# Opening a transformer trunk by quarters of the channels instead of halves

**Profiler page.** How to read it: one execution, slowest core, us unless ns; L and a number is a source line. 1 busy time by engine, 2 the same in 40 slices (tenths; PEclk the granted TensorE clock), 3 DMA queues, 4 the chain that set the end, 5 groups by cost and what they waited for, 6 DMA issues and landing times.

```text
span 1049.9 us, 18381 instructions
## 1 busy us (share of the span) xinstructions
PE 1003.9 (96%) x7731; PEld 608.3 (58%) x7731; DVE 564.4 (54%) x1192; ACT 187.9 (18%) x394; POOL 40.3 (4%) x82
## 2 busy tenths in 40 slices
PE   7999999999999999999989999999999999999894
PEld 3688667667785444443348866765878544444321
DVE  4578795868786133352235779672758622333112
ACT  4031001210223122011131110132123311110102
POOL 2100100010000000000010010001000000000000
PEclk9999999999999999999999999999999999999897
DMA  9998946297976999999999894627875599999992
GB/s 316 384 384 289 313 162 242 71 315 286 390 303 222 421 384 420 421 421 420 421 399 368 289 334 164 220 73 265 315 273 213 202 421 419 422 419 421 421 419 79
DMA packets 91851, 333.88 MB, mean 318 GB/s; under 512 B 5724, under 2 KB 6027, under 8 KB 66933
## 3 DMA queue, kind: packets, MB, share of 16 engines
q1 hardware_dynamic: 87937, 323.56, 79.4%
q0 software_dynamic: 2944, 7.12, 2.3%
q10 hardware_dynamic: 884, 1.97, 0.6%
HBM read 329.47 MB, written 1.05 MB: 315 GB/s over the span
## 4 chain that ended last, share of the span: by engine, by line
PE 80%; DVE 9%; DMA 5%; issue 2%; SPq 1%; ACT 1%; DVEq 0%; ACTq 0%
PE bank L821 78%; DMA ring<-in_moe_w_dram 3%; DMA area<-in_moe_w_dram 2%; SPq L720 1%; PE bank L1324 1%; PE bank L1098 1%; DVE wide L1988 0%; DVE area L1984 0%; DVE wide L1782 0%; PE bank L1153 0%; DVE x L2204 0%; PE bank L872 0%; DVE area L2203 0%; DVE wide L1989 0%; DVE area L1987 0%
## 5 line engine op out<-in xcount | busy, mean ns | idle before, releaser
L821 PE MATMUL bank<-ring,hT 128*32 128x512 f32 (+3 forms) x1808 | 282.1, 551 | 4.9 <-DMA ring<-in_moe_w_dram 2.1
L821 PE MATMUL bank<-hT,ring 128*32 128x256 f32 (+1 forms) x2112 | 212.9, 380 | 0.7 <-DVE hT L1806 0.7
L821 PEld LDWEIGHTS bank<-ring,hT 128*32 128x32 f32 (+2 forms) x1808 | 120.7, 134 | 139.1 <-issue 133.9
L821 PEld LDWEIGHTS bank<-hT,ring 128*32 128x32 f32 (+1 forms) x2112 | 158.1, 132 | 53.5 <-issue 6.5
L821 PE MATMUL bank<-ring,area 128*32 128x512 f32 (+1 forms) x744 | 118.0, 566 | 2.3 <-DMA area<-in_moe_w_dram 1.3
L821 PE MATMUL bank<-area 32*64 32x64 f32 (+5 forms) x648 | 89.1, 363 | 0.0
L1782 DVE SCALAR_TENSOR_TENSOR area<-ring,wide,area 128x512 f32<-128x512 f32 x114 | 85.3, 748 | 2.7
L2412 DVE TENSOR_TENSOR area<-bank,area 128x512 f32<-128x512 f32 x14 | 9.7, 692 | 130.0 <-PE bank L821 130.0
L821 PE MATMUL bank<-wide,hT 128*32 128x512 f32 (+1 forms) x376 | 76.8, 584 | 0.0
L821 PEld LDWEIGHTS bank<-ring,area 128*32 128x32 f32 (+1 forms) x744 | 43.7, 120 | 55.2 <-issue 50.3
L821 PEld LDWEIGHTS bank<-area 32*64 32x64 f32 (+4 forms) x648 | 37.8, 145 | 45.6 <-issue 44.4
(11 more groups left out here) (299 smaller groups left out, 1087.6 us busy)
## 6 DMA issues: line engine op xcount, KB each, us to landing
ring<-in_moe_w_dram SPq DMA_DIRECT2D x136, 1024.0 KB, 15.4
ring<-in_w_ada_dram SPq DMA_DIRECT2D x24, 2048.0 KB, 14.2
ring<-in_w_in_dram SPq DMA_DIRECT2D x24, 2048.0 KB, 12.0
wide<-in_moe_w_dram SPq DMA_DIRECT2D x32, 1024.0 KB, 12.6
cst<-in_moe_w_dram SPq DMA_DIRECT2D x13, 1024.0 KB, 14.6
area<-in_moe_w_dram SPq DMA_DIRECT2D x11, 1024.0 KB, 14.4
ring<-in_w_out_dram SPq DMA_DIRECT2D x4, 2048.0 KB, 9.1
ring<-in_w_br_h_dram SPq DMA_DIRECT2D x4, 1536.0 KB, 6.5
```

The source lines that it names most:

```text
L821: return pe.matmul(dst, lhsT, rhs, start=start, stop=stop, skip_group_check=True)
```

**Timings so far.**

| what | value |
|---|---|
| median of three runs | 1052.62 us (1050.9 to 1054.17) |
| profiled execution, its own time | 1051.71 us |
| its span in the trace | 1049.9 us |
| TensorE matmul busy | 1003.9 us, 96% of the span |
| VectorE busy | 564.4 us, 54% |
| ScalarE busy | 187.9 us, 18% |
| share of TensorE in the chain that ended last | 80% (VectorE 9%, DMA 5%) |
| one step of a partial sum on VectorE (128x512) | 748 ns, 114 of them |
| mean rate of DMA over the span | 318 GB/s |

**Reference program.**

```python
c_act = silu(c)
for i in range(DEPTH):
    mod = c_act @ w_ada[i] + b_ada[i]                  # 6 x D
    sh1, sc1, g1, sh2, sc2, g2 = split(mod, 6)
    h = rms_norm(x, norm1_g[i]) * (1 + sc1) + sh1
    proj = h @ w_in[i]                                 # 8 blocks of 512 columns hold u, q, k, v; then the gates
    u_hy, q, k, v, gate_hy, gate_at = split(proj)
    # hyena: filters by three sine layers and decays, then a long convolution
    y_hy = hyena_mixer(u_hy, ...)
    y_at = dilated_attention_mixer(rope(q), rope(k), v)
    merged = sigmoid(gate_hy) * (y_hy @ w_br_h[i]) + sigmoid(gate_at) * (y_at @ w_br_a[i])
    x = x + g1 * (merged @ w_out[i])
    x = x + g2 * grouped_moe(rms_norm(x, norm2_g[i]) * (1 + sc2) + sh2, ...)
return rms_norm(x, final_g)
```

**Patch.** w_ada's shift and scale come in four blocks of 256 shift and 256 scale columns, and all four go through TensorE. w_in's first 1024 columns come in four blocks of 256 rows. Each quarter's shift and scale are followed by that quarter's two products for all eight chunks. The root of the norm comes ahead of the sines; decay rates come by a broadcast DMA instead of a product, and taps, rates and tables are loaded later. Spectra start at chunk 8 instead of 5. Partial sums of later blocks are spread anew: fewer in the chunks, more in the convolution and behind it.

```diff
-EARLY = (0, 2, 1, 3)
+QUARTERS = 4
+QK = ND // QUARTERS
+QC = D // QUARTERS
 AHEAD = 8
-PARTS_FIRST = (0, 0, 1, 1, 1, 1, 2, 2, 3, 3, 3, 3, 2, 2, 2, 2, 2, 2)
-FILTER_C = 5
+U_PARTS = ((0, 0, 0, 0, 0, 0, 0, 0, 3, 3, 2, 2, 2, 1, 2, 1, 2, 2),
+           (0, 0, 2, 2, 2, 2, 2, 2, 1, 1, 1, 1, 1, 1, 1, 1, 1, 1))
+C_PARTS = ((20, 26, 32, 38, 44), (22, 27, 32, 36, 40))
+OPENING_TAPS = {(1, 2): 0, (1, 3): 1, (1, 4): 2, (1, 5): 3, (1, 6): 4, (1, 7): 5, (2, 0): 6, (2, 1): 7}
+FILTER_C = 8
...
@@ order of loads
-                yield from (("ada", 0), ("ada", 1), ("in", 0), ("ada", 2), ("in", 1), ("ada", 3), ("rest", 0), ("rest", 1),
-                            ("ada", N_EARLY))
+                for q in range(QUARTERS):
+                    yield "ada", q
+                    yield "quarter", q
...
@@ SyncE
+                elif kind == "quarter":
+                    sp.dma_start(dst.rearrange("p (k f) -> p k f", f=D),
+                                 t["w_in"][0, b * QC:(b + 1) * QC, 0:D].rearrange("(k p) f -> p k f", p=P)).then_inc(landing, 16)
                 elif kind == "ada" and b < N_EARLY:
-                    sp.dma_start(dst[:, :].rearrange("p (k f) -> p k f", f=W),
-                                 t["w_ada"][L, :, EARLY[b] * W:(EARLY[b] + 1) * W].rearrange("(k p) f -> p k f", p=P))\
-                      .then_inc(landing, 16)
+                    for a in range(2):
+                        sp.dma_start(dst[:, :].rearrange("p (k f) -> p k f", f=W)[:, :, a * QC:(a + 1) * QC],
+                                     t["w_ada"][0, :, a * D + b * QC:a * D + (b + 1) * QC]
+                                     .rearrange("(k p) f -> p k f", p=P)).then_inc(landing, 16)
...
@@ TensorE, layer 0
-                    for s, w in ((1, hw2), (2, hw3)):
-                        pe.wait_ge(a_fh, s)
...
-                        keep_clock(3, 4)
-                    rates_to_all(0)
...
-                    taps(0, 0)
-                    taps(1, 0)
-                    transposes_to_h(0)
-                    ada(1)
                     pe.wait_ge(v_vec, 4)
                     ada_post(0)
-                    ada_post(1)
-                    taps(2, 0)
-                    for c in range(AHEAD):
...
+                    transposes_to_h(0)
+                    mlp(1)
+                    for q in range(QUARTERS):
+                        w = landed("quarter", q).rearrange("p (k f) -> p k f", f=D)
+                        for c in range(AHEAD):
+                            if q + 1 == QUARTERS and c >= 4:
+                                pe.wait_ge(v_u, c - 3)
+                            for kk in range(QK):
+                                k = QK * q + kk
+                                if c == 0:
+                                    pe.wait_ge((v_hT, a_hT)[kk], q + 1)
+                                last = mm(u_part(0, c), w[:, kk, c * P:(c + 1) * P], hT[:, k, :],
+                                          k == 0 and c < AHEAD // 2, k == ND - 1)
+                            if q + 1 == QUARTERS:
+                                last.then_inc(p_u, 1)
+                            elif c + 1 == AHEAD:
+                                last.then_inc(p_uq, 1)
+                            if (q, c) in OPENING_TAPS:
+                                taps(OPENING_TAPS[q, c], 0)
+                            if (q, c) == (0, 4):
+                                mlp(2)
+                            if c == 5 and q + 1 < QUARTERS:
+                                ada(q + 1)
+                        if q + 1 < QUARTERS:
+                            pe.wait_ge(v_A1, q + 1)
+                            ada_post(q + 1)
+                            transposes_to_h(q + 1)
...
                 project(0)
-                ada_group(0, bank[6])
                 conv_turn()
...
                     conv_back(c)
+                ada_group(0, bank[6])
                 project(5)
...
@@ ScalarE, layer 0
-                    for s in range(3):
-                        sc.wait_ge(v_fu, s + 1)
-                        sc.activation(fh[:, :], fu, ACT.Sin).then_inc(a_fh, 1)
-                        if s == 0:
-                            sc.wait_ge(s_x, 16 * NT)
-                            squares(0)
-                        elif s == 1:
-                            squares(1).then_inc(a_chain, 1)
+                    sc.activation(stat[:, 10, 0:1], eps[:, :], ACT.Sqrt)
+                    sc.wait_ge(s_x, 16 * NT)
+                    squares(0)
+                    squares(1).then_inc(a_chain, 1)
                     sc.wait_ge(a_chain, 1)
                     sc.activation(rs[:, :], ss[:, :], ACT.Sqrt, bias=eps[:, :]).then_inc(a_sq, 1)
+                    sine(0)
+                    sc.wait_ge(v_rs, 1)
+                    sc.activation(xn[:, 1, 0:QC], x[:, 1, 0:QC], ACT.Copy, scale=rs[:, 1:2]).then_inc(a_xn1, 1)
+                    odd_to_h(0)
+                    sc.activation(xn[:, 1, QC:D], x[:, 1, QC:D], ACT.Copy, scale=rs[:, 1:2]).then_inc(a_xn1, 1)
+                    sine(1)
...
@@ VectorE
+                    ada_copy(0)
+                    dv.tensor_scalar(xn[:, 0, 0:QC], x[:, 0, 0:QC], rs[:, 0:1], None, ALU.mult).then_inc(v_xn, 1)
+                    first_shift_and_scale(0)
+                    even_to_h(0)
+                    dv.tensor_scalar(xn[:, 0, QC:D], x[:, 0, QC:D], rs[:, 0:1], None, ALU.mult).then_inc(v_xn, 1)
+                    angle(1)
+                    angle(2)
                     ada_copy(1)
...
                 rope(0)
-                keep_rows(0, bank[6], attended, rows_A)
-                ada_parts(8, 0, 4)
+                ada_parts(4, *C_PARTS[L][0:2])
                 rope(1)
                 conv_product(0)
                 conv_product(1)
-                ada_parts(8, 4, 8)
+                ada_parts(4, *C_PARTS[L][1:3])
                 rope(2)
...
+                keep_rows(0, bank[6], rows_A, rows_A)
                 rope(5)
...
-                ada_parts(N_LATE, 0, 2 * ND)
+                ada_parts(N_EARLY, C_PARTS[L][4], 2 * GROUP * ND)
```

More of the change, by code:

```diff
@@ L231, in trunk_kernel @@
         rates = beside()
+        rates_all = hy[:, 0:HY].rearrange("p (n c) -> p n c", n=2)
         vec_rows = beside()
@@ L294, in trunk_kernel @@
         acc_next = [area[:, cut[0] - (b + 1) * W:cut[0] - b * W] for b in range(2)]
-        acc_group = [area[:, cut[0] - (3 - b) * W:cut[0] - (2 - b) * W] for b in range(3)]
-        acc_group = [[v0.rearrange("p t n -> p (t n)")] + acc_group, [attended] + acc_group]
+        slots = [area[:, cut[0] - (3 - b) * W:cut[0] - (2 - b) * W] for b in range(3)]
+        acc_group = [[v0.rearrange("p t n -> p (t n)"), attended,
+                      xn[:, :, :].rearrange("p t d -> p (t d)")[:, 3 * W:4 * W], area[:, cut[0]:cut[0] + W]],
+                     [slots[1], slots[2], attended, slots[0]]]
         acc_qr = [area[:, 2 * W:3 * W], area[:, W:2 * W]]
-        rows_A = area[:, cut[0]:cut[0] + W]
+        rows_A = slots[0]
         rows_B = area[:, 5 * W:6 * W]
@@ L446, in trunk_kernel @@
         p_u = sem("p_u")
+        p_uq = sem("p_uq")
         a_u = sem("a_u")
@@ L571, in place_blocks @@
                     free.append((u, key))
-                elif kind == "rest":
-                    first = (L, "in", b, None)
-                    space, low = plan[first][:2]
+                elif kind == "quarter" and b % 2:
+                    first = (L, kind, b - 1, None)
+                    low = plan[first][1]
                     u = low + 1
-                    plan[key] = space, u, landings[u] + 16, []
-                    free = [f for f in free if f[0] // 2 != low // 2] + [(low, first), (u, first)]
+                    plan[key] = halves[u], u, landings[u] + 16, []
+                    free += [(low, first), (u, key)]
                 else:
@@ L584, in place_blocks @@
                     u = 2 * r
-                    plan[key] = ring[r], u, landings[u] + 16, olds[:1] if olds[0] == olds[1] else olds
-                    free += [(u, key), (u + 1, key)]
+                    if kind == "ada" and b < N_EARLY:
+                        landings[u] += 16
+                    plan[key] = halves[u] if kind == "quarter" else ring[r], u, landings[u] + 16, olds[:1] if olds[0] == olds[1] else olds
+                    if kind != "quarter":
+                        free += [(u, key), (u + 1, key)]
                 landings[u] += 16
@@ L597, in released @@
             if kind == "ada":
-                return (p_ada, (1, 2, 0, 3)[b]) if L == 0 and b in (0, 1, 3) else (v_ada, L * N_ADA + b + 1)
+                return (p_ada, b + 1) if L == 0 and b < N_EARLY else (v_ada, L * N_ADA + b + 1)
+            if kind == "quarter":
+                return (p_uq, b + 1) if b + 1 < QUARTERS else (p_u, AHEAD)
             if kind == "next":
@@ L639, in turn_bank @@
         def turn_bank(L, j):
-            return bank[4 + j if L else (0, 3, 4, 7)[j]]
+            return bank[4 + j]
         def u_part(L, c):
```

(189 more changed lines are left out.)

22 lines of the change are left out of this document (3 added, 19 removed).

**Predicted.** TensorE was taken to set the time: 11.5 us gained at the start, 12.3 us given back, plus convolution sums, written as about +1 us, or -2 with hidden borders; forecast no change, 1052 us, range 1046 to 1057.

**Outcome.** The kernel now needs 0.81% more time.

The changed kernel takes 1060.76 us (median of four runs, 1060.39 to 1064.85) against 1052.45 us for the kernel before in the same session: ratio 1.0081, 95% interval 1.0059 to 1.0103, so 8.3 us slower. The profiled execution took 1060.82 us, its span in the trace is 1059.0 us, 9.1 us over the span before.

The account below looks back on a forecast made before the run.

Parts of the forecast that it names:

- the price of these sums: Convolution: six partial sums of 0.75 us instead of four before the second pair of products add up to 1.5 us.
- one sum more in layer 1: Convolution of layer 1: one more partial sum, of 0.75 us, in the same place, before the second pair of products.
- the first product of w_in: Opening, TensorE: starts near 18.5 us instead of 29.95 us, 11.5 us earlier, needing one block of w_ada, not two.
- 12.3 us more behind it: Opening, behind the earlier start: added blocks, sums, transposes, taps, filter layers, borders and last-quarter waiting give back 12.3 us.
- the first block of w_ada: Opening, loads: with x and the small loads 3.6 MB are needed, so it is there at about 13.5 us.
- a block of w_ada: Opening, TensorE: a block's products take 1.92 us; three blocks instead of one behind the start add 3.8 us.
- each of three borders: Opening, between quarters: each waits about 0.8 us for sums, shift and scale and hT, 2.4 us in all.
- Tap products between chunks: Opening, behind the start: three more tap products, counted at half of 1.56 us each, add 2.3 us.
- The one wait in the last quarter: Opening, last quarter: a chunk is done in 1 us, faster than VectorE takes chunks, which adds 1 us.
- the slow first chunk: Opening: the first chunk took 3.02 us against 1.82 in the kernel before; this may stay or go.
- 0.8 us in the opening: Opening in total: 12.3 us more work and waiting against a start 11.5 us earlier, so nothing is left.

**Why the prediction was wrong.**

The prediction said no change, 1052 us and 1057 at most, and the changed kernel took 1060.76. The main cause of the loss is where the later partial sums were put, not the opening. Of 9.1 us between the two traces, 6.0 us lie in the two convolutions and at one late block of weights. With the new opening kept, but four sums instead of six or five ahead of each pair of VectorE's products in the convolution and one block's sums moved ahead of the scores, those 6.0 us were gone and the kernel was 0.32% slower than before (0.11 to 0.53), not 0.81%. The step of the prediction that failed is the price of these sums: 1.5 us at the first wait that they lengthen and one sum more in layer 1, and nothing for the buffer that they hold.

**The opening came out near the forecast, in part by luck.** The prediction had the first product of w_in 11.5 us earlier and 12.3 us more behind it. The traces have 10.0 us (29.95 to 19.93) and 12.5 us. The start was mis-sized: the first block of w_ada was forecast for 13.5 us, where the prediction's own figures (2.1 MB by 10 us, 3.6 MB needed, 374 GB/s) give 14.0, and its products start at 14.79 us and waited for it. Behind the start several terms hold: a block of w_ada takes 1.92 us, and each of three borders waits 0.80 us for hT, as forecast. Tap products between chunks cost a little more than their own time, since a chunk of four records takes 1.06 us start to start there (36.24 to 37.30) and 0.91 us in a row of them. The one wait in the last quarter is 0.20 us, not the 1 us forecast. That the sum still comes to 12.5 is owed to the clock. The prediction named the slow first chunk before and left open whether it would stay: the traced execution of the kernel before lost 1.6 us at a granted clock of 0.61 behind its first product of w_in, and that of the changed kernel lost none there. At full clock in both, the work behind the start is 14.1 us more, and the opening costs about 4.1 us, not 2.5 (an estimate from these rows). With one border's wait taken away the convolution of layer 0 began 1.75 us earlier, 0.8 us of it from the border, and so did the values behind it: TensorE's work sets the opening, and splitting it into quarters adds work and borders.

**The sum was added up too low.** The prediction's own terms are 0.8 us in the opening, 1.5 us in the first convolution and one sum of 0.75 us in the second, together about 3 us, yet it wrote +1 and forecast no change. Added up rightly they give about 1055.7 us, still inside its range; what went beyond that is in the convolution, the late block and the opening.

**The convolution was seen only up to the first wait.** The prediction counted two more sums ahead of the second pair of products, 1.5 us. TensorE's wait there did grow by 1.57 us (1.16 to 2.73), and the one in layer 1 by 0.8 us. But in layer 0 VectorE also has two more sums in each of the next two places, and the rows to keep, before its last results of the convolution. In the kernel before it had slack there, as the row ahead of the last rotation of layer 0 on VectorE shows (1.42 us of waiting for TensorE):

```profile
166.65 0.76 DVE L1959 TENSOR_TENSOR area<-bank,cst 128x256 f32<-128x256 f32 x2 [1.42 <-PE bank L821]
```

The new load uses that up and goes beyond it, and 3.2 us are lost in layer 0, not 1.5.

**The slow clock is not what cost it.** In the profiled execution the granted clock stood at 0.50 to 0.55 from 149 to 152 us, behind the wait of 2.73 us, and four chunks of products back took 6.31 us instead of 4.66. That looks like 1.65 us lost. With the wait filled by products that compute nothing, the clock was 1.00 and the products took 4.69 us, and the values started at 172.05 us instead of 172.11: TensorE then waited 1.45 us for VectorE. The Trainium skill says in "TensorE: Matmul & The Clock Gate", section "What's actually happening", that the default state is throttled and activity releases the throttle. This trace agrees, with half of the clock behind an idle stretch of 2.73 us; another execution kept 1.00 behind an idle stretch of 2.75 us. Here half speed cost 0.2 us from the transposes to the values (54.53 against 54.36), because VectorE set the pace of that stretch.

**The late block was not foreseen at all.** The prediction counted the sums as time on VectorE, not as a hold on buffers. The sums of the sixth later block of w_ada ended ahead of the scores before, and at 707.6 us after. Until then their buffer was not free, the queue of SyncE stood at a load for 38.5 us, and the gate's block of w_in behind it was asked for at 708.04 us instead of 662.93. TensorE waited 1.81 us for it. With these eight sums put into a stretch where VectorE had waited 6.5 us for TensorE, the load was issued at 684.38 us and the wait was gone.

What stays open: the last 0.6 us of the 9.1 were not followed up, and no run had the new placement with the old opening, so the opening's share is read from traces and from what remained. With the sums moved, 3.4 us remained (1.2 to 5.6), in a comparison of executions with and without half clock in the opening. The fastest executions, all at a mean granted clock of 0.993, took 1050.20 us before, 1054.13 with the sums moved and, in another session, 1060.39 as changed: 3.9 us for the opening, which fits the estimate of 4.1, and 6.3 us for the sums.

**What to carry to other kernels.**

Work put off from an early stage needs a place where its engine really waits: follow that engine to the last result the next stage needs, not to the first wait it lengthens. A step that reads a weight buffer also holds it, so for each step that moves later, ask which load stands behind that buffer in the queue. And a start that comes 10 us earlier is worth only what the same work costs after it: a finer split adds borders, and here more blocks on the engine that sets the pace.

**What was not expected of the hardware.**

The granted clock fell or stayed after waits of the same length. After a wait of 2.73 us it fell to 0.50 (149 to 151 us) in the changed kernel, and after one of 2.75 us it stayed at 1.00 in the run with only the sums ahead of the scores. These rows are the windows of the changed kernel, then of that run (columns: time, its length, busy PE, PEld, DVE, ACT, POOL, granted clock, DMA share, GB/s):

```profile
149.00:151.00 2.00, 2.00 (x9) 1.82 (x8) 1.93 (x3) 0.00 (x0) 1.96 (x4) 0.50 0.14 56
```

```profile
149.00:151.00 2.00, 2.00 (x16) 1.88 (x15) 1.89 (x4) 0.00 (x0) 1.40 (x3) 1.00 0.30 99
```

In the opening a border wait of 0.81 us was followed by a clock of 0.51 for ten microseconds in one execution and by 1.00 in another, with the same code up to there, and this made 4.9 us. The kernel before shows it too: behind a wait of 0.74 us its clock was 0.61 from 29.95 to 34.32 us. What decides it stays open. So two executions of one kernel may differ by several microseconds, and stretches are best compared between landmarks, with the granted clock of both beside them.
